# Layer 1's windowed attention: heads handled in pairs, mask added by an identity product, scale inside the exponential

**Profile.** How to read it: one execution, slowest core, us unless ns; L and a number is a source line. 1 busy time by engine, 2 the same in 40 slices (tenths; PEclk the granted TensorE clock), 3 DMA queues, 4 the chain that set the end, 5 groups by cost and what they waited for, 6 DMA issues and landing times.

```text
span 3073.7 us, 43779 instructions
## 1 busy us (share of the span) xinstructions
PE 2861.1 (93%) x18162; PEld 2552.9 (83%) x18162; DVE 2010.0 (65%) x2974; ACT 1176.9 (38%) x1580; POOL 523.2 (17%) x400
## 2 busy tenths in 40 slices
PE   5999999879999999999789999888989998989999
PEld 3888887759888888888747999887989997989999
DVE  3767754476768676465476656985566779756665
ACT  4212254465222251223445334444444443444433
POOL 0200100010101011010000112991000049700000
PEclk8999999999999999999889999999999998999999
DMA  7556532104556454453202666452556663425555
GB/s 242 181 166 185 164 99 83 56 1 122 167 185 192 130 157 137 142 166 113 70 13 67 183 177 177 121 156 89 161 155 171 172 174 108 144 90 178 157 165 145
DMA packets 593174, 427.39 MB, mean 139 GB/s; under 512 B 16848, under 2 KB 571088, under 8 KB 592720
## 3 DMA queue, kind: packets, MB, share of 16 engines
q1 hardware_dynamic: 592976, 424.59, 46.5%
HBM read 423.50 MB, written 1.05 MB: 138 GB/s over the span
## 4 chain that ended last, share of the span: by engine, by line
PE 66%; POOL 12%; DVE 10%; ACT 7%; DMA 3%; issue 3%; SPq 0%; POOLq 0%; ACTq 0%; DVEq 0%
PE ps L716 19%; PE ps L717 18%; PE ps L718 18%; POOL cb_product L2354 6%; DVE w_lo L1612 5%; ACT w_hi L1156 4%; POOL cb_sum L2360 3%; DVE tap_t L2303 1%; PE pm L1014 1%; PE ps L994 1%; DMA raw<-in_w_in 1%; PE ps L1002 1%; POOL cc_product L2354 1%; PE pm L894 1%; PE ps L917 1%
## 5 line engine op out<-in xcount | busy, mean ns | idle before, releaser
L716 PE MATMUL ps<-h_hi,w_hi 128*128 128x256 f32 (+1 forms) x3744 | 1197.5, 320 | 73.4 <-DVE h_lo L1736 23.5
L717 PE MATMUL ps<-h_lo,w_hi 128*128 128x256 f32 (+1 forms) x3744 | 1187.9, 317 | 0.0
L718 PE MATMUL ps<-h_hi,w_lo 128*128 128x256 f32 (+1 forms) x3744 | 1187.3, 317 | 0.0
L1612 DVE TENSOR_TENSOR w_lo<-raw,w_hi 128x2048 fp32r<-128x2048 f32 (+2 forms) x376 | 809.8, 2154 | 357.2 <-ACT w_hi L1156 354.5
L716 PEld LDWEIGHTS ps<-h_hi,w_hi 128*128 128x128 f32 x3744 | 726.1, 194 | 126.7 <-issue 61.3
L1156 ACT CAST w_hi<-raw 128x2048 fp32r<-128x2048 f32 (+2 forms) x376 | 631.1, 1678 | 489.7 <-PE ps L718 306.6
L717 PEld LDWEIGHTS ps<-h_lo,w_hi 128*128 128x128 f32 x3744 | 726.0, 194 | 43.8 <-issue 0.5
L718 PEld LDWEIGHTS ps<-h_hi,w_lo 128*128 128x128 f32 x3744 | 725.4, 194 | 43.3
L2327 POOL TENSOR_TENSOR act_lo<-sil,act_hi 128x512 fp32r<-128x512 f32 (+1 forms) x132 | 160.1, 1213 | 1955.8 <-DVE act_hi L1850 1390.4
L716 PE MATMUL ps<-act_hi,w_hi 128*128 128x256 f32 (+1 forms) x1122 | 368.9, 329 | 8.2 <-POOL act_lo L2327 8.2
L717 PE MATMUL ps<-act_lo,w_hi 128*128 128x256 f32 (+1 forms) x1122 | 367.7, 328 | 0.0
(11 more groups left out here) (276 smaller groups left out, 2997.9 us busy)
## 6 DMA issues: line engine op xcount, KB each, us to landing
chunk_w<-in_ada_t SPq DMA_DIRECT2D x128, 512.0 KB, 3.4
raw<-in_w_in SPq DMA_DIRECT2D x62, 1024.0 KB, 5.4
raw<-in_ffn_pre_wi SPq DMA_DIRECT2D x88, 512.0 KB, 5.3
raw<-in_ffn_post_wi SPq DMA_DIRECT2D x88, 512.0 KB, 5.3
raw<-in_ffn_pre_wo SPq DMA_DIRECT2D x32, 704.0 KB, 4.6
raw<-in_ffn_post_wo SPq DMA_DIRECT2D x32, 704.0 KB, 4.7
raw<-in_w_ffn_gate SPq DMA_DIRECT2D x44, 512.0 KB, 4.0
raw<-in_w_ffn_up SPq DMA_DIRECT2D x44, 512.0 KB, 5.3
```

Of the source, the lines that this page charges most:

```text
L716: pe.matmul(o, hi, x_hi[:, k, tok], start=k == 0, stop=False)
L717: pe.matmul(o, hi, x_lo[:, k, tok], start=False, stop=False)
L718: return pe.matmul(o, weights(w_lo[u.low], u, k, m * P, P), x_hi[:, k, tok], start=False, stop=k == u.run.kc - 1)
L1612: nc.vector.tensor_tensor(w_lo[u.low][:, 0:n], whole[:, 0:n], w_hi[u.slot][:, 0:n].bitcast(F32), ALU.subtract).then_inc(lo_ready, 1)
```

**Starting point.**

| what | value |
| --- | --- |
| time, median of 3 runs | 3076.77 us (3072.92 to 3082.53) |
| profiled execution, its own time | 3075.38 us |
| its span in the trace | 3073.7 us |
| TensorE busy (PE) | 2861.1 us, 93% |
| VectorE busy (DVE) | 2010.0 us, 65% |
| ScalarE busy (ACT) | 1176.9 us, 38% |
| chain that ended last | PE 66%, POOL 12%, DVE 10%, ACT 7% |
| scores of layer 1's attention, first start | 1546.68 us |
| first product of the output projection behind it | 1642.91 us |

**Computes.**

```python
def window_gqa(h_lat, h_ctx, w_qkv, w_o, q_gain, k_gain, sink, cos, sin, ctx_out):
    ...
    s_w = jnp.einsum('bnqhgd,bnkhd->bnhgqk', qb, k_w).astype(jnp.float32) * scale
    s_c = jnp.einsum('bnqhgd,bkhd->bnhgqk', qb, k_c).astype(jnp.float32) * scale
    ...
    s_w = jnp.where(valid[None, :, None, None], s_w, NEG_INF)
    sink_b = jnp.broadcast_to(sink_f[None, None, :, :, None, None], s_w.shape[:-1] + (1,))
    p = jax.nn.softmax(jnp.concatenate([s_w, s_c, sink_b], axis=-1), axis=-1)
    ...
    o = jnp.einsum('bnhgqk,bnkhd->bnqhgd', p_w, v_w) + jnp.einsum('bnhgqk,bkhd->bnqhgd', p_c, v_c)
    out_l = o.reshape(B, L, B_WIDTH) @ w_o
```

**Patch.** A stage of its own, `pairs`, takes the place of `soft` for this layer (the other uses of `soft` stay). An item is now two heads of one 128-partition chunk and one query tile: 16 items. Scores of the two heads go to the upper and the lower 64 rows of the array, into two banks; the mask is added in PSUM by a product of the identity with the band, in fp32r; one reduction takes the maximum of both heads; the exponential reads PSUM and applies the scale; the sink's terms are small operations for both heads at once. The weighing alternates between the two column halves of the array. Normalised weights have one buffer for each head, and the transposed blocks of a head go through one bank for each head. Three preparations on VectorE come first: fp32r copies of identity and band, and the negated sink.

```diff
+            def pairs(s):                                     # TensorE
+                b = s.b
+                waits_of(pe, s)
+                n = B_Q_HEADS // 2 * 2
...
+                def scores(i):
+                    hp, q = divmod(i, 2)
+                    kv = 2 * hp // B_GROUP
+                    if i >= 2:
+                        pe.wait_ge(S["s_probs"], b["s_probs"] + 2 * (i - 1))
+                    for side, lanes in enumerate(sides):
+                        pe.matmul(ps[i % 2][:, side, :], gq[lanes, hp, q * P:(q + 1) * P],
+                                  gk[lanes, kv // 2 + (0 if kv % 2 == side else 2), :], start=True, stop=False)
+                    for side in range(2):
+                        last = pe.matmul(ps[i % 2][:, side, 0:SEQ], ident_r, band_r[:, q * SEQ:(q + 1) * SEQ], start=False, stop=True)
+                    last.then_inc(S["s_scores"], 1)
+
+                def turn(i):
+                    for side in range(2):
+                        pe.wait_ge(S["s_attn"], b["s_attn"] + 2 * i + side + 1)
+                        if i:
+                            pe.wait_ge(S["s_copied"], b["s_copied"] + 2 * i + side - 1)
+                        for k in range(4):
+                            last = pe.transpose(ps[2][:, side, k * P:(k + 1) * P], attn[:, side, k * P:(k + 1) * P], con("ident"))
+                        last.then_inc(S["s_turned"], 1)
+
+                def weigh(i):
+                    hp, q = divmod(i, 2)
+                    kv = 2 * hp // B_GROUP
+                    pe.wait_ge(S["s_copied"], b["s_copied"] + 2 * i + 2)
+                    if q == 0 and hp >= 2:
+                        pe.wait_ge(S["s_out"], b["s_out"] + hp - 1)
+                    for k in range(4):
+                        for side, lanes in enumerate(sides):
+                            last = pe.matmul(pm[lanes, hp % 2, q * P:(q + 1) * P], gv[:, k, kv * HD:(kv + 1) * HD],
+                                             pair_t[:, 2 * (i % 2) + side, k * P:(k + 1) * P], start=k == 0, stop=k == 3)
...
+            def pairs(s):                                     # ScalarE
...
+                for i in range(n):
+                    r = 2 * (i % 2)
+                    act.wait_ge(S["s_neg"], b["s_neg"] + i + 1)
+                    if i >= 2:
+                        act.wait_ge(S["s_attn"], b["s_attn"] + 2 * (i - 1))
+                    for side in range(2):
+                        nc.scalar.activation(probs[:, r + side, :], ps[i % 2][:, side, :], ACT.Exp, bias=stats[:, 12 + r + side:13 + r + side],
+                                             scale=HD ** -0.5, accum_out=stats[:, 20 + r + side:21 + r + side]).then_inc(S["s_probs"], 1)
+                    act.wait_ge(S["s_shift"], b["s_shift"] + i + 1)
+                    nc.scalar.activation(stats[:, 16 + r:18 + r], stats[:, 16 + r:18 + r], ACT.Exp).then_inc(S["s_sink"], 1)
+                    if i:
+                        copied(i - 1)
+                copied(n - 1)
...
+            def pairs(s):                                     # VectorE
...
+                def maximum(i):
+                    r = 2 * (i % 2)
+                    dve.wait_ge(S["s_scores"], b["s_scores"] + i + 1)
+                    nc.vector.tensor_reduce(stats[:, 8 + r:10 + r], ps[i % 2][:, :, :], AX, ALU.max).then_inc(S["s_max"], 1)
...
+                def normed(i):
+                    r = 2 * (i % 2)
+                    dve.wait_ge(S["s_rcp"], b["s_rcp"] + i + 1)
+                    for side in range(2):
+                        if i:
+                            dve.wait_ge(S["s_turned"], b["s_turned"] + 2 * i + side - 1)
+                        nc.vector.tensor_scalar(attn[:, side, :], probs[:, r + side, :], stats[:, 28 + r + side:29 + r + side], None,
+                                                ALU.mult).then_inc(S["s_attn"], 1)
...
+                for i in range(n):
+                    if i + 1 < n:
+                        maximum(i + 1)
+                        negative(i + 1)
+                        shift(i + 1)
+                    total(i)
+                    reciprocal(i)
+                    normed(i)
+                    if i >= 3 and i % 2:
+                        chunk_out((i - 3) // 2)
+                chunk_out(n // 2 - 1)
```

More of the change, by code:

```diff
@@ L210, in __init__ @@
                      after=None, mod=None, layer=None, which=None, wi=None, wo=None, dim=None, dest=None, ch0=0, rot=None, cos=None,
-                     sin=None, tiles=None, items=(), scale=None, v=None, out=None, per=None, swap=False,
+                     sin=None, tiles=None, items=(), scale=None, v=None, out=None, per=None,
                      pair=None, i=None, filler=None, steps=(), conv=None, next=None, early=0, runs=(), beside=None, late=None):
@@ L222, in __init__ @@
             self.tiles, self.items, self.scale, self.v, self.i = tiles, items, scale, v, i
-            self.out, self.per, self.swap, self.filler, self.runs, self.steps, self.conv, self.next, self.early = out, per, swap, filler, runs, steps, conv, next, early
+            self.out, self.per, self.filler, self.runs, self.steps, self.conv, self.next, self.early = out, per, filler, runs, steps, conv, next, early
             self.b = Counter(counts)
@@ L335, in value_units, with soft @@
         return Stage("values", run=add(run), tiles=tiles, dest=dest, h=norms[-1])
-    def soft(items, scale, v, out, per, waits, swap=False, filler=None, beside=None):
+    def soft(items, scale, v, out, per, waits, filler=None, beside=None):
         n = len(items)
-        return Stage("soft", items=items, scale=scale, v=v, out=out, per=per, waits=waits, swap=swap, filler=filler, beside=beside).takes(
+        return Stage("soft", items=items, scale=scale, v=v, out=out, per=per, waits=waits, filler=filler, beside=beside).takes(
             s_scores=n, s_masked=n, s_max=n, s_neg=n, s_probs=n, s_sink=n if items[0]["sink"] is not None else 0,
             s_total=n if items[0]["sink"] is not None else 0, s_rcp=n, s_attn=n, s_turned=n,
-            s_copied=n, s_chunk=n // per, s_hi=n // per, s_out=n // per, s_swap=2 if swap else 0, s_swapped=2 if swap else 0)
+            s_copied=n, s_chunk=n // per, s_hi=n // per, s_out=n // per)
     def plan_layer0():
@@ L375, in plan_layer1 @@
         v = value_units(Run("gv", 1, KC, 2 * P, cols_of(b_w_qkv[0], D + B_KV_HEADS * HD, 2 * P), "act"), 4, "gv")
[L376 to L385, removed]
+        s = Stage("pairs", waits=[("head_done", k.b["head_done"] + 1), ("psum_read_act", v.run.f0 + 1)])
+        n = B_Q_HEADS // 2 * 2
+        s.takes(s_swap=2, s_swapped=2, s_tables=3, s_scores=n, s_max=n, s_neg=n, s_shift=n, s_probs=2 * n, s_sink=n, s_total=n,
+                s_rcp=n, s_attn=2 * n, s_turned=2 * n, s_copied=2 * n, s_chunk=n // 2, s_hi=n // 2, s_out=n // 2)
         run = add(Run("gwo", 4, KC, 2 * P, cols_of(b_w_o[0], 0, 2 * P), "dve"))
@@ L508, in build @@
     rot_gain = place("rot_gain", (2, P))
+    ident_r = place("ident_r", (P,), chunk_at + SEQ * 4, F32R)
+    band_r = place("band_r", (2 * SEQ,), chunk_at + SEQ * 4 + P * 4, F32R)
     arena = at[0]
@@ L551, in build @@
     prob2, logits = tmp("prob2", 16, (BOTH,)), tmp("logits", 4, (2, BOTH))
+    pair_t = tmp("pair_t", 12, (4, BOTH))
     lam_t = tmp("lam_t", 12, (2, HD))
@@ L983, in soft @@
                 waits_of(pe, s)
[L984 to L987, removed]
                 def scores(i):
@@ L1023, in soft @@
                         beside(s, i)
+                    if i + 2 < n:
+                        scores(i + 2)
+                    turn(i)
+                    if i:
+                        weigh(i - 1)
+                weigh(n - 1)
+            def pairs(s):
+                b = s.b
+                waits_of(pe, s)
+                n = B_Q_HEADS // 2 * 2
+                for c in range(2):
+                    pe.matmul(bank[c], con("swap"), gk[:, c, :], start=True, stop=True).then_inc(S["s_swap"], 1)
+                pe.wait_ge(S["s_swapped"], b["s_swapped"] + 2)
+                pe.wait_ge(S["s_tables"], b["s_tables"] + 3)
+                sides = (slice(0, HD), slice(HD, P))
+                def scores(i):
[27 more added lines that the diff above has]
+                                             pair_t[:, 2 * (i % 2) + side, k * P:(k + 1) * P], start=k == 0, stop=k == 3)
+                    if q:
+                        last.then_inc(S["s_chunk"], 1)
+                scores(0)
+                scores(1)
+                for i in range(n):
@@ L1127, in branch_out @@
                 sweep(pe, s.run, lambda u: dense(u, SEQ, x_of(s)))
-            todo = dict(ada=ada, statistics=statistics, ffn_in=dense_run, proj=dense_run, heads=heads, values=values, diff=diff, soft=soft,
+            todo = dict(ada=ada, statistics=statistics, ffn_in=dense_run, proj=dense_run, heads=heads, values=values, diff=diff, soft=soft, pairs=pairs,
```

(64 more changed lines are left out.)

**Outcome.** The kernel now needs 1.2% less time.

The kernel takes 3040.74 us (median; 3039.62 to 3041.34), against 3076.4 us before: a ratio of 0.9878, 95% interval 0.9865 to 0.9891. It is faster by 35.7 us, 1.2%, where 18 us were forecast. The profiled execution has a span of 3038.7 us, against 3073.7.

A forecast was written before the change was run, and what follows sets the result against it. TensorE was taken to bound layer 1's attention: half clock until about 1568 us, then 13.5 pairs at 3.9 us and 4 us of tail, ending near 1625 instead of 1643, about 18 us saved: 3059 us, between 3049 and 3073.

The forecast's parts named there:

- TensorE bounds the stage: Layer 1's attention: TensorE, busy 27.00 of 27 us at full clock, sets the pace, two items costing it 5.32 us.
- the single buffers of the new stage: Single buffers of attn and of the transposes could expose waits; part of the slow case, 5.6 us a pair, 3083 us.
- row halves overlap: Scores of a pair: products on opposite row halves work at the same time, so 2.10 us become about 1.05.
- column halves overlap: Weighing of a pair: if column halves work together, which no row showed, it falls from 2.04 us towards 1.02.
- 0.4 us for switching between shapes: TensorE's loop: allowance for changing product shapes, with which a pair was put at 3.9 us.
- the half clock until 1568 us: Start of the stage: half clock stays until about 1568 us, a pair costing some 7 us, two to three pairs done.
- the forecast's tail: End of the stage: 4 us after the remaining 13.5 pairs, ending near 1625 us instead of 1643.
- VectorE close behind TensorE: Loop of the stage: VectorE falls from 4.55 us for two items to 3.4 a pair, ScalarE about the same.

**Why the prediction was right in kind and wrong in size.**

The forecast was 18 us, to 3059 us; the kernel gained 35.7 us, to 3040.7 us. The main cause: the two heads of a pair work side by side in TensorE's array. A pair costs TensorE 3.40 us where two single heads cost 5.32; over 16 pairs that is 30.7 us of the 37.2 us by which the stage became shorter. It is shown by undoing it: with scores, transposes and weighing of the two heads forced one after the other and all else of the change kept, a pair took 5.79 us and the kernel 3084.8 us, 0.36% slower than the kernel before, though VectorE and ScalarE then had about half of their time free.

TensorE could set the pace at 3.40 us only because VectorE had been relieved as well. VectorE's work for two items was 4.55 us before (23.10 of 27 us, at 5.32 for two items), so by an estimate from these rows the overlap alone would have left the loop at 4.55 us; no run has the overlap with all of VectorE's old work.

**That TensorE bounds the stage: right.** It was busy 27.00 of 27 us in the loop before and again after, so the single buffers of the new stage, which the forecast named as a risk, exposed no wait there.

**That row halves overlap: right.** The forecast took it from layer 0's attention, where two score products took 1.13 us and a single one elsewhere 1.12. Now the scores of a pair take 1.06 us; with a full-array product put between the two they took 1.06 us each, a pair 4.64 us and the kernel 3066 us.

**That column halves overlap: forecast as likely, and right.** Sixteen records of two heads take 1.03 us, eight of one head took 1.02. With one head's four products ahead of the other's they took 1.51 us, and with full-array transposes between the heads 1.02 us each. The Trainium skill, "TensorEngine Tiling (Array Packing)", section "Key Properties", says that tiles operate independently and can run their matmuls in parallel; this trace agrees, with these 1.03 us, and adds that the order of the products decides how much of it is had.

**The step that failed first: 0.4 us for switching between shapes.** The forecast added up 1.05 us of scores, 0.25 of masks, 1.18 of transposes and 1.02 of weighing, 3.5 us, and then put 3.9 for "some switching between shapes". The pieces measured 1.06, 0.34, 0.97 and 1.03, together 3.40. The prices had been read from start to start of neighbouring blocks of different shape, so a change of shape was already in each of them; the surcharge counted it twice. Only the mask products were dearer than estimated, and eight transposes in one block were cheaper than twice four. Over the 13.5 pairs that the forecast put behind the half clock this is 13.5 x 0.5 = 7 us.

**The step that failed most: the half clock until 1568 us.** The forecast kept the stretch at half clock as it was, 21 us of the stage for its first 2.5 pairs. After the change the clock was back at full 4.6 us after the first scores, not 22, and of the stage's 59.0 us the same 2.5 pairs took 59.0 - 13.5 x 3.40 - 4 = 9 us (4 us being the forecast's tail). That is 12 us less than the forecast's 21, and with the 7 it makes up the 19 us by which the stage was shorter than forecast. How much of the 12 is the clock was not measured by itself. By an estimate, 17 us more at half clock lose about half their work, some 8 us, as a pair's scores took 2.01 us at half clock and 1.06 at full; the rest is in filling the loop. The change rewrote what TensorE does in that very stretch, and the clock came back between 4.6 and 25.5 us after the first scores in variants of the new kernel; it should have been a range, not a constant.

**VectorE close behind TensorE: right.** The forecast gave VectorE 3.4 us a pair against TensorE's 3.9; it measured 3.0 (busy 23.91 of 27 us) against 3.40, and ScalarE 2.6 (20.64 of 27 us). With the mask added by VectorE instead of the identity product, VectorE was busy 28.62 of 30 us, a pair took 3.92 us, and the kernel 3045.7 us against 3040.7. So the identity product, at 0.34 us a pair on the busiest engine, is worth it, now that the overlap has brought TensorE's pair down to 3.40 us.

**What stays open: why the clock rose so much earlier.** These times are read from one execution of each kernel. That TensorE stood idle for 2.65 us at the start of the stage before is for the most part not the answer: with that gap filled, the clock returned 18.2 us after the first scores instead of 21.9, and the time was the same within its interval (ratio 0.9994, 0.9984 to 1.0004). A gap of 3.00 us put into the new kernel delayed it from 4.6 to 11.9 us. And with the score products of the two heads in turn TensorE was busy without a gap and stayed at half clock for 25.5 us. That difference is not one execution's alone: the mean clock over the whole program was 0.970 to 0.971 in all four executions of the new kernel and in all four with only its weighing in turn, where the clock returned after 4.6 us too, and 0.967 to 0.969 in all ten with the scores in turn. So the early clock came with the score products side by side; why is not shown. Of the 37.2 us, 6.5 lie outside the loop's period, in the start with its half clock and in filling and emptying the loop.

**What to carry to other kernels.**

Where products use half of the rows or of the columns, put the two halves next to each other in TensorE's order: in this kernel neighbours cost what one does, a full-array product between them undoes it, and the same half four times in a row loses part of it. Price a new loop by start-to-start durations of the old one's blocks and add nothing for the change of shape that they already hold. Work taken off an engine that does not pace the loop pays only once the pacing engine has become as short; here the overlap and VectorE's relief needed each other. Give a stretch at half clock a range when the change rewrites what TensorE does in it.

**What the runs showed of the hardware.**

Products on the two column halves of the array overlap in part even when the order is one head after the other: what I take for the second head's first product started 0.49 us after the first head's, whose eight records alone take 1.02 us, and the two heads together took 1.51 us. And a TensorE that is busy 10.00 of 10 us, twice in a row, can be granted half clock throughout, as it was with the score products of the two heads in turn.
